# Head projections moved among the attention steps, ordered first transfers, and GpSimd held back in the pooled ranges

### What is the reference?

```python
for i in range(DEPTH):
    g = norm_g[i]
    h = rmsnorm(x, g[0])
    if i % 2 == 0:
        e = i // 2
        mix = attn_shortconv_mixer(h, mix_w_in[e], q_norm_g[e], k_norm_g[e],
                                   sconv_w[e], mix_w_out[e], tables)
    else:
        o = i // 2
        mix = pool_mixer(h, pool_w[o], pool_scale[o])
    x = x + rmsnorm(mix, g[1])
    y = conv_ffn(rmsnorm(x, g[2]), ffn_w_up[i], ffn_conv_w[i], ffn_w_down[i])
    x = x + rmsnorm(y, g[3])

def attn_shortconv_mixer(h, ...):
    proj = h @ w_in
    q, k, v, gate_b, gate_c, conv_in = jnp.split(proj, splits, axis=-1)
    q = apply_axial_rope(rmsnorm(q, q_g), tables)
    k = apply_axial_rope(rmsnorm(k, k_g), tables)
    attn_out = gqa_block_attention(q, k, v)
    conv_out = gate_b * dwconv3(gate_c * conv_in, conv_w)
    return jnp.concatenate([attn_out, conv_out], axis=-1) @ w_out

def pool_mixer(h, pool_w, pool_scale):       # windows w = 2, 4, 8, 16
    ...
        mean = (cs[:, hi] - cs[:, lo]) / cnt
        pooled = (mean - xf).astype(h.dtype)
        outs.append(jnp.einsum('bsc,cd->bsd', pooled, pool_w[gi]))
    return jnp.concatenate(outs, axis=-1) * pool_scale
```

### Which lines change?

Head stage: layer 0 keeps ("pre", 0), ("k", 0), ("q", 0, 0), ("v", 0), ("q", 0, 1), ("pre", 1), layer 2 seven items; the rest is put into the fill list, its first part within the first ten steps at fixed steps (`FRONT`), the queries of block 1 and the gate products further down. The fill rate is 2.8 a step up to step 200 and 2.2 then. GpSimd takes half of the squares of blocks 1 to 3. The head stage's queries and keys are squared and rotated straight from PSUM, without a copy. TensorE waits for each chunk of a normalised block and no longer for the last. First transfers: x's block 1 waits until chunk 5 of block 0 has landed, blocks 2 and 3 for the block before them, the first weights for chunk 3, the others for chunk 7. Layer 2 takes the last range's norm later, with its root in SBUF. Pooled ranges: the two differences of chunks 0 and 1 stand right behind those of chunks 6 and 7, GpSimd's next window waits for them, and the root of the map's output stays in PSUM.

```diff
-ATT = {0: 100.0, 2: 1300.0}
+ATT = {0: 100.0, 2: 1192.0}
 LEAD_ITEMS = {
-    0: [("pre", 0), ("k", 0), ("q", 0, 0), ("q", 0, 1), ("pre", 1), ("q", 0, 2), ("q", 0, 3), ("v", 0), ("pre", 2),
-        ("v", 1), ("k", 1), ("q", 1, 0), ("q", 1, 1), ("pre", 3), ("q", 1, 2), ("q", 1, 3), ("z", 0, 0), ("z", 0, 1),
-        ("v", 2), ("k", 2), ("v", 3), ("k", 3)],
-    2: [("v", 0), ("v", 1), ("z", 0, 0), ("z", 0, 1), ("k", 0), ("q", 0, 0), ("q", 0, 1), ("q", 0, 2), ("q", 0, 3),
-        ("k", 1), ("q", 1, 0), ("q", 1, 1), ("q", 1, 2), ("q", 1, 3), ("v", 2), ("k", 2), ("v", 3), ("k", 3)],
+    0: [("pre", 0), ("k", 0), ("q", 0, 0), ("v", 0), ("q", 0, 1), ("pre", 1)],
+    2: [("v", 0), ("k", 0), ("q", 0, 0), ("q", 0, 1), ("v", 1), ("q", 0, 2), ("q", 0, 3)],
 }
+FRONT_ITEMS = {
+    0: [("q", 0, 2), ("q", 0, 3), ("k", 1), ("v", 1), ("pre", 2), ("k", 2), ("v", 2), ("pre", 3), ("k", 3), ("v", 3)],
+    2: [("k", 1), ("z", 0, 0), ("k", 2), ("v", 2), ("k", 3), ("v", 3)],
+}
+FRONT = {0: {0: 4, 2: 5, 4: 7, 6: 8, 8: 10}, 2: {0: 2, 4: 4, 8: 6}}
-RATE = 2.7
+RATE = (2.8, 2.2)
...
-def fill_items():
-    out = [("z", 0, 2), ("z", 0, 3)] + [("gb", 0, t) for t in range(4)]
+def fill_items(li):
+    out = list(FRONT_ITEMS[li])
+    out += [("z", 0, t) for t in range(4) if ("z", 0, t) not in out]
+    out += [("q", 1, j) for j in range(4)]
+    out += [("gb", 0, t) for t in range(4)]
...
         for kc in range(NCH):
+            if a // 512 < 4 and self.h0_of is not None:
+                self.h_ready(self.h0_of, a // 512, kc)
...
-            credit += 2 * RATE
+            if i < 10:
+
+                values(i)
+                while self.n_items < FRONT[li].get(i, 0):
+                    next(f)
+                continue
+            credit += 2 * RATE[i >= 200]
...
+        if self.now < ATT[li] - 1:
+            dve.wait_ge(self.act_done, ("rsq",) + full)
+            dve.wait_ge(self.cos_landed, ("cos", li, self.table_of(key)))
+            self.vdid(dve.stt(a[:, :], bk, self.col(f"g{key[0]}{li // 2}"), self.ct[:, :], ALU.mult, ALU.mult), ("ra0",) + full)
+            self.vdid(dve.shuffle(b[:, :], bk), ("rb",) + full, *self.freed(full))
+            return
         dve.wait_ge(self.mm_done, full)
         self.vdid(dve.copy(a[:, :], bk), ("qc",) + full, *self.freed(full))
...
-        yield from self.side.until(base + 16.8)
-        self.vec_sub(li, r, 0, self.ev[4])
         yield from self.side.until(base + 17.8)
         self.vec_fin(li, r, 6, self.sbw, 16, self.hf[0], 16, self.pool_done, ("win", li, r, 6, 3))
-        yield from self.side.until(base + 18.8)
-        self.vec_sub(li, r, 1, self.ev[5])
+        self.vec_sub(li, r, 0, self.ev[4])
         yield from self.side.until(base + 19.8)
         self.vec_pool_h(li, r, 4, self.hf[0], 16)
         yield from self.side.until(base + 20.8)
         self.vec_fin(li, r, 7, self.sbw, 16, self.hf[1], 16, self.pool_done, ("win", li, r, 7, 3))
+        self.vec_sub(li, r, 1, self.ev[5])
...
-            self.vdid(dve.two(self.ev2[i][:, 0:n], self.ev2[i][:, 0:n], self.hf[0][:, 0:n], ALU.mult), ("xm2", li, r, i))
+            more = self.freed(("S3", li, r)) if i == 7 else []
+            self.vdid(dve.two(self.ev2[i][:, 0:n], self.ev2[i][:, 0:n], self.span([6, 7], n), ALU.mult),
+                      ("xm2", li, r, i), *more)
...
                 if c == 7 and k == 1:
-                    pool.wait_ge(self.vec_done, ("pooled", li, r, 6))
+                    pool.wait_ge(self.vec_done, ("pooled", li, r, 0))
                 if c == 4 and k == 1:
-                    pool.wait_ge(self.vec_done, ("pooled", li, r, 7))
+                    pool.wait_ge(self.vec_done, ("pooled", li, r, 1))
...
+        pool.wait_ge(self.x_landed[3], ("x0", 0, 3))
+        self.fetch(0)
+        pool.wait_ge(self.x_landed[7], ("x0", 0, 7))
+        for k in range(1, NSLOT):
             self.fetch(k)
...
+        sp.wait_ge(self.x_landed[5], ("x0", 0, 5))
         self.sp_tables(sp, 0, 0)
         for tt in range(1, 4):
             c = self.x_landed[7 + tt]
+            if tt > 1:
+                sp.wait_ge(self.x_landed[6 + tt], ("x0", tt - 1, 0))
```

More of the change, by code:

```diff
@@ L370, in __init__ @@
         self.ring_order = {0: {}, 2: {}}
+        self.root_list = {0: [], 2: []}
         self.bank_by = before["bank_by"] if before else {}
@@ L530, in tensor @@
         self.pe = pe
+        self.h0_of = None
         self.side = Beside()
@@ L729, in pe_norm_chain @@
         for d in range(NCH):
-            yield from self.side.until(base + (11.3 + 0.5 * d if r < 2 else 3.5 + 0.1 * d))
+            yield from self.side.until(base + (11.3 + 0.5 * d if r < 2 else 6.5))
             if d == 0:
@@ L744, in proj, with h_ready @@
         self.last = ins
-    def h_ready(self, li, tt):
+    def h_ready(self, li, tt, kc):
         if li == 0:
-            self.pe.wait_ge(self.vec_done, ("h0", 0, tt, 7))
+            self.pe.wait_ge(self.vec_done, ("h0", 0, tt, kc))
         else:
-            self.pe.wait_ge(self.vec_done, ("h0", 2, (0, 1, 2, 2)[tt], 7))
+            self.pe.wait_ge(self.vec_done, ("h0", 2, (0, 1, 2, 2)[tt], kc))
     def pe_item(self, li, it, nextbank):
@@ L766, in pe_item @@
             self.ev_note(("pre", tt))
+            if tt > 1:
+                self.root_list[0].append((0, "pre", tt))
             return
@@ L769, in pe_item @@
             tt = it[1]
-            self.h_ready(li, tt)
+            self.h0_of = li
             if kind == "k":
@@ L798, in pe_item @@
                 for kc in range(NCH):
+                    self.h_ready(li, tt, kc)
                     a = tt * 512 + tk * 128
@@ L875, in pe_item, with sq0_by @@
             yield
+    def sq0_by(self, tt, c):
+        return self.pool_done if tt and c % 2 else self.act_done
     def pe_stat(self, li, nextbank):
@@ L888, in pe_stat @@
         ins.then_inc(self.mm_done.h, self.mm_done.mark(key, ("rsqused", li, i)))
+        self.root_list[li].append(key)
         self.ev_note(key[1:])
@@ L907, in pe_lead @@
             self.now = LEAD[li] + i
-            if li == 2 and it == ("v", 2):
-                self.side.drain()
             m = 0
@@ L935, in fill @@
         def fill():
-            for it in fill_items():
+            for it in fill_items(li):
                 if it[0] == "o" and it[2] == 0:
@@ L942, in fill @@
                     m += 1
-                    self.real = True
                     yield
-                    if m == 5 and self.owing is not None and self.owing != it:
+                    if m == (28 if it[0] == "v" else 7) and self.owing is not None and self.owing != it:
                         self.pe_stat(li, otherbank)
+                self.n_items += 1
         f = fill()
-        self.real = False
+        self.n_items = 0
         steps = [(qt, j, kc) for qt in range(4) for j in range(4) for kc in range(16)]
@@ L1276, in act_pool_chain @@
             ins.then_inc(self.act_done.h, self.act_done.mark(("sq4", li, r, d)))
-        yield from self.side.until(base + 29.3)
+        yield from self.side.until(base + 28.95)
         act.wait_ge(self.mm_done, ("s4", li, r, 7))
@@ L1285, in act_norm_chain @@
         for d in range(NCH):
-            yield from self.side.until(base + (3.8 + d if r < 2 else 0.8 + 0.35 * d))
+            yield from self.side.until(base + (3.8 + d if r < 2 else 2.35 + 0.5 * d))
             act.wait_ge(self.x_by(1, r, d), ("x", 1, r, d))
@@ L1289, in act_norm_chain @@
             ins.then_inc(self.act_done.h, self.act_done.mark(("sq2", 2, r, d)))
-        yield from self.side.until(base + (15.3 if r < 2 else 4.3))
+        yield from self.side.until(base + (15.3 if r < 2 else 6.85))
         act.wait_ge(self.mm_done, ("s2", 2, r, 7))
         s = self.span([6, 7], b - a)
-        self.act_root(s, s, (("r2", 2, r), []), 1.0 / D)
+        if r < 2:
+            self.act_root(s, s, (("r2", 2, r), []), 1.0 / D)
+        else:
+            self.act_root(s, self.hf[0][:, 0:b - a], (("r2", 2, r), self.freed(("S2", 2, r))), 1.0 / D)
     def act_last_chain(self, r, base):
@@ L1306, in act_event @@
             act.wait_ge(self.mm_done, key)
-            self.act_root(bk, bk, (("rp", tt), []), 1.0 / D)
+            if tt < 2:
+                self.act_root(bk, bk, (("rr",) + full, []), 1.0 / D)
+            else:
+                self.act_small_root(li, full, bk, 1.0 / D)
         elif kind in ("k", "q"):
-            act.wait_ge(self.vec_done, ("qc",) + full)
+            if self.now < ATT[li] - 1:
+                src = self.bank(self.banks(full)[0])
+                act.wait_ge(self.mm_done, full)
+            else:
+                src = self.at[self.ring(full)][:, :]
+                act.wait_ge(self.vec_done, ("qc",) + full)
             i = self.nrsq
@@ L1318, in act_event @@
             act.wait_ge(self.mm_done, full)
[L1319 to L1327, removed]
+            self.act_small_root(li, full, bk, 1.0 / 64)
         elif kind == "v":
```

(94 more changed lines are left out.)

14 lines of the change are left out of this document (8 added, 6 removed).

### Where does the old version spend its time?

The page is one execution under the profiler, slowest core; times in us unless marked ns, Lnnn a source line. Parts: engine busy times, 40 slices in busy tenths (PEclk is TensorE's granted clock), DMA queues, the critical chain, the costliest instruction groups (busy, mean ns, idle before and its releaser), DMA issues.

```text
span 3110.9 us, 43956 instructions; the slowest of 8 cores (3104.6 to 3110.9 us)
## 1 busy us (share of the span) xinstructions
PE 2848.5 (92%) x18431; PEld 1608.7 (52%) x18520; DVE 1995.0 (64%) x2439; ACT 1704.5 (55%) x2219; POOL 1318.9 (42%) x1168
## 2 busy tenths in 40 slices
PE   4799988999998998999968999889999999899996
PEld 1233323666565665666633333246665666566664
DVE  4565565747789585846565565557485868958282
ACT  3576775536454554545436776745355645454342
POOL 2312155725456363525242114456273645635251
PEclk8899999999999999999999999999999999999998
DMA  6211212666656564666612112236665665557684
GB/s 155 41 31 31 42 34 38 112 111 102 107 95 105 88 110 86 104 115 102 117 38 48 32 31 48 41 55 115 104 113 90 107 105 95 102 104 145 108 145 90
DMA packets 73302, 267.60 MB, mean 86 GB/s; under 512 B 7824, under 2 KB 7952, under 8 KB 73104
## 3 DMA queue, kind: packets, MB, share of 16 engines
q0 software_dynamic: 61632, 241.20, 46.5%
q1 hardware_dynamic: 11472, 23.58, 2.5%
HBM read 497.53 MB, written 8.39 MB: 163 GB/s over the span
## 4 chain that ended last, share of the span: by engine, by line
PE 65%; DVE 18%; ACT 9%; POOL 4%; issue 2%; DMA 1%; SPq 0%; DVEq 0%; ACTq 0%; POOLq 0%
PE ps L247 65%; DVE tmp L261 8%; DVE hT L261 4%; ACT pt L253 3%; POOL xT L257 2%; DVE at L261 1%; ACT tmp L252 1%; POOL hT L257 1%; ACT L253 1%; DVE at L273 1%; DVE ev L261 1%; DMA xT<-xT 1%; ACT hT L252 1%; ACT ps L253 1%; POOL sq L257 0%
## 5 line engine op out<-in xcount | busy, mean ns | idle before, releaser
L247 PE MATMUL ps<-hT,w 128*128 128x342 bf16 (+6 forms) x9484 | 1544.1, 320 | 68.1 <-DVE tmp L261 35.7
L247 PEld LDWEIGHTS ps<-hT,w 128*128 128x128 bf16 x9536 | 921.1, 98 | 665.5 <-issue 78.6
L261 DVE SCALAR_TENSOR_TENSOR tmp<-ps,prm,tmp 128x682 f32<-128x682 f32 (+4 forms) x1056 | 969.2, 926 | 374.8 <-ACT tmp L252 355.1
L252 ACT ACTIVATE tmp<-ps,prm 128x682 f32<-128x682 f32 (+4 forms) x528 | 436.2, 829 | 641.9 <-PE ps L247 640.1
L247 PE MATMUL ps<-act,w 128*128 128x342 bf16 (+5 forms) x4224 | 646.7, 309 | 12.2 <-DVE act L261 10.6
L253 ACT ACTIVATE pt<-ps,cst 128x1024 bf16<-128x1024 f32 x512 | 537.8, 1115 | 168.5 <-PE ps L247 168.5
L247 PEld LDWEIGHTS ps<-act,w 128*128 128x128 bf16 x4224 | 412.3, 98 | 218.4 <-DVE act L261 13.4
L257 POOL TENSOR_TENSOR act<-tmp,tmp 128x682 bf16<-128x682 f32 (+4 forms) x252 | 413.5, 1641 | 176.5 <-ACT tmp L252 175.2
L293 POOL DMA_DIRECT2D w<-w_up x264 | 152.5, 578 | 398.2 <-PE ps L247 356.7
L252 ACT ACTIVATE sqa<-ps 128x340 bf16<-128x340 f32 (+3 forms) x192 | 87.3, 455 | 362.2 <-PE ps L247 362.2
L252 ACT ACTIVATE tmp<-tmp 128x682 f32<-128x682 f32 (+4 forms) x264 | 201.9, 765 | 19.6 <-DVE tmp L261 19.3
(11 more groups left out here) (111 smaller groups left out, 2339.2 us busy)
## 6 DMA issues: line engine op xcount, KB each, us to landing
w<-w_up POOLq DMA_DIRECT2D x264, 512.0 KB, 5.7
w<-w_dn POOLq DMA_DIRECT2D x96, 704.0 KB, 7.1
w<-w_out POOLq DMA_DIRECT2D x32, 512.0 KB, 5.2
w<-w_in POOLq DMA_DIRECT2D x22, 512.0 KB, 5.5
xT<-xT SPq DMA_DIRECT2D x3, 2048.0 KB, 27.6
cos<-cosT SPq DMA_DIRECT2D x12, 256.0 KB, 2.9
wp<-w_pool POOLq DMA_DIRECT2D x6, 512.0 KB, 6.3
yT<-xT SPq DMA_DIRECT2D x8, 343.5 KB, 3.5
```

Source lines behind the costliest of these rows:

```text
L247: return self.ride(self.e.matmul(out, lhsT, rhs, start=start, stop=stop), last)
L252: return self.ride(self.e.activation(out=out, in_=in_, func=func, scale=scale), last)
L261: return self.ride(self.e.scalar_tensor_tensor(out=out, in0=in0, scalar=scalar, in1=in1, op0=op0, op1=op1), last)
```

### What were the times without the change?

| what | value |
|---|---|
| time, median of three | 3110.61 us |
| time of the profiled execution | 3112.52 us |
| its span | 3110.9 us |
| TensorE matmul busy | 2848.5 us (92%) |
| VectorE / ScalarE / GpSimd busy | 1995.0 / 1704.5 / 1318.9 us |
| chain that ended last | TensorE 65%, VectorE 18%, ScalarE 9%, GpSimd 4% |
| first projection matmul, layer 0 | 35.67 us |
| first exponential, layer 0 | 123.2 us |
| first exponential, layer 2 | between 1650 and 1655 us |
| TensorE busy, 160 to 200 us (among the steps) | 39.36 of 40 us |

### What was predicted before the run?

TensorE was taken to bound nearly the whole kernel, VectorE's root chains the head stages of layers 0 and 2. Gains of 38, 17 and 20 us, sum 75, cut to 70 for stalls, gave 3040 us, range 3008 to 3072.

### Faster or slower?

New time over old: 1.0085, so slower.

The change made the kernel slower. Against runs of the kernel before on the same chip, the ratio is 1.0085 (95% interval 1.0061 to 1.0109): 3135.67 and 3139.00 us against 3110.3 us.

A forecast was written before the change was run, and what follows sets the result against it.

The forecast's parts named there:

- First transfers: Start of layer 0: x's first quarter no longer shares the queues with three others; first normalisation at an estimated 17 us.
- Layer 0, step 10 near 80 us: Layer 0's head stage and first attention steps: step 10 moves from near 138 to near 80 us; layer gain 38 us.
- The 45 us of VectorE work: Layer 0 up to step 10: four norms of 5.36 us and eight rotary chains of some 2.9 us, plus waits between.
- comes back as 20 us: Layer 0, deeper: four query and two gate projections and ten steps' fill, 91 matmuls of 0.216 us, cost 20 us.
- 16 us of matmuls come back: Layer 2: the projections moved out of its head stage cost 16 us of matmuls later.
- Layer 2: Third layer: step 10 moves from near 1665 to near 1632 us, 16 us come back, gain 17 us.
- Pooled ranges: Pooled layers: with GpSimd held, two thirds of TensorE's waits for VectorE's tmp (18.6 and 14.6 us) go; gain 20 us.
- The way to the other side: Attention loops: key rotary chains stall steps, fill spills behind loops, held GpSimd delays gate products; 3120 us, chance of slower 0.04.

### Why was the prediction wrong?

The main cause: among the attention steps TensorE is the bound, so a projection moved there from the head stage is paid in full, and more than its price comes on top as waits and a lower clock. With the ordered transfers and the pooled part but without the move the kernel took 3087.8 to 3089.1 us; the whole change took 3135.7 to 3139.0 us, and each of the two attention loops was some 50 us longer. Moving only two gate products per attention layer made the kernel without the move 10 us slower. That the waits come from the rotary chains is argued from where they stand, not shown by a run of its own, and the move was measured together with the edits that go with it (squares and rotations straight from PSUM, waits by chunk, GpSimd's squares, the later norm ahead of layer 2). Point by point, against a forecast of 3040 us (3008 to 3072):

- **First transfers: right.** The first normalisation was put at 17 us; it started at 15.59 us, 14.6 us earlier than before, and alone the ordered transfers brought 11 to 17 us.
- **Layer 0, step 10 near 80 us: too early by 24 us.** It came at 103.6 us in place of 141.7 us, a gain of 38.1 us and not 58. The 45 us of VectorE work were taken as the bound, but in these steps VectorE is busy 27.7 of 57.9 us: scores stand in order behind each key's rotary chain, and the second key's chain waits for a new position table. Of the stretch from step 0 to 10, TensorE waited 26 us and had a mean clock of 0.73. Issuing the same items ahead of the first step moved step 10 by only 6.8 us and left the total the same, so this miss is not what turned the sign.
- **"comes back as 20 us" and "16 us of matmuls come back": the step that failed.** The moved matmuls were priced at their full speed, 0.216 us each, and nothing else. 52.2 and 50.2 us came back from step 10 to 255. The work itself was 24.0 and 20.5 us, against the kernel without the move, so the count of matmuls was near; the price lacked 39.7 us of waits and 16.9 us of lower clock over both loops. From step 10 to 48, where the moved items stand, TensorE had been busy for all of 53.3 us; it now stood still for 12.5 of 84.9 us in layer 0 and 15.7 of 87.0 us in layer 2. A query or key in the loop is more than its matmuls: it is also a copy on VectorE, squares and a root on ScalarE and two products on GpSimd, and each stands in order before something that the steps need.
- **Layer 2:** 33 us were forecast ahead of step 10 and 28.6 us came, which is near. With 50.2 us given back, a forecast gain of 17 us became a loss of 21.6 us.
- **Pooled ranges: right in mechanism, too large.** 20 us were forecast; the MLP stretches became 12.7 us shorter (9.3 and 3.4 us), and with the transfers held the same the part was worth 7 to 13 us. All twelve differences into hT fell to 0.87 us, from a median of 3.33 us, and the waits for VectorE's tmp from 33.2 to 7.9 us, so more than two thirds went; but waits for the last gate product rose from 10.2 to 14.4 us and those for the squares from 3.9 to 9.8 us.
- **The way to the other side** named stalls at the key chains, a fill list that spills behind the loops and delayed gate products, 3120 us. The stalls came: TensorE waited for keys 12.2 us before step 10 of layer 0 and 5.2 us once in each loop. But they do not carry the loss: with all of layer 0's keys put ahead of the first step the kernel took 3134.7 to 3140.1 us, as with the whole change. The spill did not come: from step 255 to the first MLP tap the kernel takes 25.1 us as before (25.2). The waits for gate products grew by 4.2 us over both pooled layers. Loops longer by more than the moved work were in no rival.

How a query's chain can hold up the steps is seen at 302 us in the kernel after (timeline, start, us, instruction). The query is not one of the moved ones: it is the first of block 3, which stood in the fill list before too. With the moved items ahead of it, its squares fall at step 115 in place of step 99, behind the end of a later group of 16 steps:

```profile
301.43 1.54 DVE L267 SCALAR_TENSOR_TENSOR at<-z,prm,at 128x512 f32<-128x512 f32 x2
...
301.97 0.39 PE L253 MATMUL ps<-qT,kT 64*128 64x512 bf16 x2
303.08 0.69 DVE L267 SCALAR_TENSOR_TENSOR convT<-at,ps 128x512 bf16<-128x512 f32 x1
303.69 0.95 DVE L287 RECIPROCAL den<-den 128x128 f32<-128x128 f32 x1
304.55 0.63 DVE L279 COPY at<-ps 128x512 f32<-128x512 f32 x1
305.21 0.63 ACT L258 ACTIVATE rsq<-at 128x512 bf16<-128x512 f32 x1 [4.41 <-DVE at L279]
...
305.75 2.10 ACT L259 ACTIVATE pt<-ps,cst 128x1024 bf16<-128x1024 f32 x2
...
306.90 0.61 PE L253 MATMUL ps<-qT,kT 64*128 64x512 bf16 x2 [4.54 <-ACT pt L259]
```

The query's copy stands on VectorE behind a convolution and a reciprocal. ScalarE's square waits for the copy, and the exponentials stand behind the square, though their scores have been there since 302.4 us. TensorE stands still for 4.54 us, and the clock follows. In the kernel without the move the same squares come at 268.3 us, and from 266 to 274 us TensorE has no pause over 0.4 us. Windows of the place in the kernel after:

```profile
296.00:302.00 6.00, 6.00 (x39) 1.91 (x37) 4.00 (x4) 3.40 (x4) 2.10 (x2) 1.00 0.30 40
302.00:312.00 10.00, 5.46 (x21) 1.72 (x20) 5.96 (x10) 2.64 (x3) 2.52 (x2) 0.66 0.02 3
```

Fully busy at 1.00, then 0.66 on average over the ten us of the pause and what follows, so for two thirds of them at 1.2 GHz. The Trainium skill, "TensorE: Matmul & The Clock Gate", section "HAM oscillation — how this bites in real kernels", tells of a matmul kernel whose waits for DMA drop the matmul clock to half and whose next matmuls then run cold; the trace agrees, with a wait for ScalarE in place of DMA.

Open: what of the 39.7 us of waits in the loops belongs to which item. With 2.7 fill matmuls a step throughout the changed kernel took 3134.3 to 3135.5 us, and with the ones-product of a query's or key's squares issued at its old place 3137.3 to 3145.3 us, so it is no single one of these. 28.2 us of them stand between steps 10 and 48, among the moved items; that the chains there collide with the steps as at 302 us is argued. The rest stands further down, among items that both kernels fill in and that only fall at other steps. Moving the queries alone was not tried, and neither was the move without the edits that go with it.

### What carries over to other kernels?

Before moving work from a stage with gaps into a stage that looks calmer, read which engine bounds the second stage: at 92% busy on TensorE it has little to give, and 44.5 us of matmuls cost 101 us there while 54.5 us were won ahead of it. Move the smallest piece first: two gate products per attention layer (6.9 us of matmuls) showed the exchange rate, 8 to 9 us paid for under 3 us won. Work that is already in the second stage moves too: it falls at other steps and can meet other work there. An earlier start of a stage proves nothing: the first exponential came 77.5 us earlier, and the kernel ended 23 us later.

### What did the runs show of the hardware?

A VectorE difference of two windows of one SBUF tile, 0.86 us when alone, took up to 6.06 us while GpSimd worked through its own SBUF products. The one at 1163.26 us before ended at 1169.31 us; GpSimd's products beside it:

```profile
1163.16 1.63 POOL L257 TENSOR_TENSOR act<-tmp,tmp 128x679 bf16<-128x679 f32 x1
1164.74 1.64 POOL L257 TENSOR_TENSOR sb<-sa 128x686 f32<-128x686 f32 x1
...
1166.94 1.63 POOL L257 TENSOR_TENSOR act<-tmp,tmp 128x679 bf16<-128x679 f32 x1
```

It ended 0.74 us after the third of them. All twelve differences of the kernel before began while such a product ran, and all ended 0.73 to 0.76 us after the end of one, whether one product had gone by, two or three: VectorE's operation was held until GpSimd's had ended, and was not merely slowed. With GpSimd's next product held until the difference is done, all twelve took 0.86 to 0.87 us, and GpSimd's busy time over the whole change rose by 4.9 us, though it also took over squares in layer 0. The Trainium skill, "SBUF — State Buffer", section "Who interferes with whom", has a VectorE instruction with two SBUF inputs contend with a GpSimd instruction that reads SBUF, and calls the pair of ports that they share an exclusive lock; by that rule a difference waits for GpSimd's product and does not run slower beside it, and the trace agrees.

A wait taken away need not shorten anything: 6.5 us of waits in layer 0's loop for ScalarE's roots (at) vanished when the ones-product of the squares was issued at the fifth matmul of the next item in place of the seventh, and the loop took 422.5 us in place of 422.8 us (mean of the eight cores).
